# A streaming-encoder block on eight cores: merge and MLP three periods behind the front, attention as one stream

## The diff under test

The back of block m moves from period m+2 to period m+3 (`LAG = 3`). The attention of blocks 0 and 1 stays in periods 1 and 2; that of blocks 2 to 7 becomes one list that is strewn over periods 3 to 9 together. Waits that guard reused buffers follow the new distance. A few waits are new, all on SyncE but for the ones that change their condition, and one on GpSimd goes.

```diff
+LAG = 3
 def make_order():
     order = part("PRO", 0) + weave(part("AD", 0), part("X", 0))
-    for k in range(NN + 2):
+    attention = []
+    for k in range(NN + LAG):
...
-        if k >= 2:
-            m = k - 2
+        if k >= LAG:
+            m = k - LAG
             mw = part("M", m) + part("W", m, 0, 5)
...
             main += lat + weave(heads[:9] + heads[29:], part("AE", 0) + part("AG", 0))
+            heads = heads[9:29]
...
-            if k <= 1:
-                gla = weave(gla, heads if k == 0 else heads[9:29])
+            if k < LAG:
+                gla = weave(gla, heads)
             gla += part("GT", k)
-            if k >= 1:
-                gla += part("MH", k - 1)
+            if k >= LAG - 1:
+                gla += part("MH", k - LAG + 1)
...
-        if k == 1:
-            main = weave(main, cv[12:28])
-        if k == 2:
+        if 1 <= k < LAG:
+            main = weave(main, cv[12:28] if k == 1 else cv[28:42])
+        if k == LAG:
             last = max(i for i, e in enumerate(main) if e[0] == "M1")
-            main = weave(main[:last], cv[28:]) + main[last:]
-        order += spread(main, part("A", k - 1) if 1 <= k <= NN else [])
+            main = weave(main[:last], cv[42:]) + main[last:]
+
+        if k < LAG:
+            order += spread(main, part("A", k - 1) if k >= 1 else [])
+        elif k < NN + LAG - 1:
+            attention += main
+        else:
+            order += spread(attention, [e for n in range(LAG - 1, NN) for e in part("A", n)]) + main
     return order
...
@@ gla_q, and alike in gla_kv, alpha and the recurrence
-                    if n >= 2:
-                        act.wait_ge(*at("pe_ff", n - 2, 1, 7, 3))
+                    if n >= LAG:
+                        act.wait_ge(*at("pe_ff", n - LAG, 1, 7, 3))
...
@@ values, on GpSimd
-                        if n >= 5:
-                            pool.wait_ge(*at("P", 3, steps_of(3) - 1, 1))
...
@@ norm_store, on SyncE
+                    if u == 0 and n:
+                        for point in (("hts", n - 1), ("krs", n - 1), ("kst0", n - 1, 6), ("kst1", n - 1, 7), ("vst0", n - 1, 2), ("vst1", n - 1, 3), ("qst0", n - 1, 2), ("qst1", n - 1, 3)):
+                            sp.wait_ge(*at(*point))
@@ attention, on SyncE
+                            if n and p == 1:
+                                sp.wait_ge(*at("ots0", n - 1, 6))
+                                sp.wait_ge(*at("ots1", n - 1, 7))
@@ merge_head and merge_in, on SyncE
-                if n + 1 < NN:
-                    sp.wait_ge(*at("pe_dec", n + 1, 3))
+                if n + LAG - 1 < NN:
+                    sp.wait_ge(*at("pe_dec", n + LAG - 1, 3))
...
-                g = n + 1
+                g = n + LAG - 1
```

More of the change, by code:

```diff
@@ L167, in make_order @@
             main += gla
-        if k == NN:
-            main += part("MH", k - 1)
+        elif k - LAG + 1 < NN:
+            main += part("MH", k - LAG + 1)
         cv = part("CV", 0)
@@ L879, in row_norm @@
                             act.wait_ge(*at("cact"))
-                        if n >= 3:
-                            act.wait_ge(*at("pe_h", "h2", n - 3, 3))
+                        if n > LAG:
+                            act.wait_ge(*at("pe_h", "h2", n - 1 - LAG, 3))
                         A.activation(out=xn[:, tt, :], in_=x1[:, tt, :], func=AF.Square, scale=1.0 / 32, accum_out=ssx[:, tt:tt + 1]).then_inc(*sig("ssx", n, tt))
@@ L888, in row_norm2 @@
                     act.wait_ge(*at("x1", n, 1, tt))
-                    if n + 2 < NN:
-                        act.wait_ge(*at("pe_h", "h", n + 2, 3))
-                        act.wait_ge(*at("lat_act", n + 2, 3))
+                    if n + LAG < NN:
+                        act.wait_ge(*at("pe_h", "h", n + LAG, 3))
+                        act.wait_ge(*at("lat_act", n + LAG, 3))
                     if n:
@@ L912, in run @@
                                     act.wait_ge(*at("pe_f", n - 1, 31))
-                                act.wait_ge(*at("ogs", min(n + 1, NN - 1)))
+                                act.wait_ge(*at("ogs", min(n + LAG - 1, NN - 1)))
                             for k2 in range(2):
@@ L1226, in run @@
                                     dve.wait_ge(*at("pe_f", n - 1, 31))
-                                dve.wait_ge(*at("ogs", min(n + 1, NN - 1)))
+                                dve.wait_ge(*at("ogs", min(n + LAG - 1, NN - 1)))
                             for k2 in range(2):
@@ L1322, in alpha @@
                     dve.wait_ge(*at("cst2", "all"))
-                    if n >= 2:
-                        dve.wait_ge(*at("pe_ff", n - 2, 1, 7, 3))
+                    if n >= LAG:
+                        dve.wait_ge(*at("pe_ff", n - LAG, 1, 7, 3))
                     elif n:
@@ L1346, in gla_gate @@
                         dve.wait_ge(*at("ggt", n, tt, half))
-                        if n == 1:
-                            dve.wait_ge(*at("og", 0, 3, 3))
+                        if 1 <= n < LAG:
+                            dve.wait_ge(*at("og", n - 1, 3, 3))
                         X.scalar_tensor_tensor(out=sg[:, tt, 512 * half:512 * half + 512], in0=bt[i][:, :], scalar=1.0, in1=bank_f("gg", n, tt, half)[:, :], op0=ALU.add, op1=ALU.mult).then_inc(*sig("sg", n, tt, half))
@@ L1377, in recurrence @@
                         dve.wait_ge(*at("pe_ogT", n, tt))
-                        if n >= 2:
-                            dve.wait_ge(*at("pe_f", n - 2, 31))
+                        if n >= LAG:
+                            dve.wait_ge(*at("pe_f", n - LAG, 31))
                         if n:
@@ L1573, in merge @@
                                 pool.wait_ge(*at("mgy", n, cp, 3, k2))
-                                pool.wait_ge(*at("og", min(n + 1, NN - 1), 3, 3))
-                                if n == NN - 1:
+                                pool.wait_ge(*at("og", min(n + LAG - 1, NN - 1), 3, 3))
+                                if n > NN - LAG:
                                     pool.wait_ge(*at("pe_ff", n - 1, 1, 7, 3))
@@ L1707, in row_norm @@
                         for tt in range(NTT):
-                            if n >= 3:
-                                sp.wait_ge(*at(f"xst{tt}", n - 3))
+                            if n > LAG:
+                                sp.wait_ge(*at(f"xst{tt}", n - 1 - LAG))
                             Y.dma_start(out=x1[:, tt, :], in_=block_rows(n)[tt]).then_inc(*landed(f"xin{tt}", "X", n))
@@ L1763, in recurrence @@
                         sp.wait_ge(*at("ogT", n, NTT - 1, 1))
+                        if n:
+                            sp.wait_ge(*at("ogs", n - 1))
                         Y.dma_start(out=OG_s[n], in_=ogT[:]).then_inc(*landed("ogs", n))
@@ L1853, in merge_in @@
                 Y.dma_start(out=R1[:, 16:24, :], in_=OT_s[n]).then_inc(*landed("OTin", n))
-                if n + 3 - 1 < NN:
-                    sp.wait_ge(*at("xn", "h", n + 2, 3))
+                if n + LAG < NN:
+                    sp.wait_ge(*at("xn", "h", n + LAG, 3))
                 for tt in range(NTT):
```

## What the kernel has to compute

```python
h   = modulate(rms_norm(x, norm1_g), shift1, scale1)      # x: (16, 2048, 1024)
proj = h @ w_in                                           # split into GLA, MLA, merge gates
y_a = gla_branch(...)    # 4 heads, a state carried from chunk to chunk of 64 tokens
y_b = mla_branch(...)    # 16 heads of 96, block-causal softmax attention, then w_o
gate_a, gate_b = split(sigmoid(merge_logits + b_merge))
x   = x + gate1 * ((gate_a * y_a + gate_b * y_b) @ w_out)
h2  = modulate(rms_norm(x, norm2_g), shift2, scale2)
x   = x + gate2 * (square(relu(h2 @ w1)) @ w2)            # 1024 -> 4096 -> 1024
```

## Where the time went without the edit

| | us |
|---|---|
| median of 3 runs | 3683.1 (3680.7 to 3728.0) |
| the profiled execution, its time | 3698.6 |
| its span on the slowest core | 3697.3 |
| TensorE matmul busy | 2944.9 (80%) |
| ScalarE busy | 1650.6 (45%) |
| GpSimd busy | 1195.8 (32%) |
| VectorE busy | 972.4 (26%) |

### One profiled run, no edit

One profiled execution on the slowest core, in us unless ns is written; L12 is line 12 of the kernel. 1 busy time (PEld: TensorE's weight loads), 2 busy tenths in 40 slices (PEclk: granted clock), 3 DMA queues, 4 the chain that ended last, 5 costly groups with the idle time before them and its releaser, 6 DMA issues.

```text
span 3697.3 us, 51289 instructions; the slowest of 8 cores (3664.1 to 3697.3 us)
## 1 busy us (share of the span) xinstructions
PE 2944.9 (80%) x13720; PEld 1340.6 (36%) x13971; DVE 972.4 (26%) x1980; ACT 1650.6 (45%) x3152; POOL 1195.8 (32%) x1809
## 2 busy tenths in 40 slices
PE   4566757669977898779987798769977898899889
PEld 0222123234433443334433343334433443343344
DVE  2323233330244103430034303430244103210120
ACT  0313244235543565446753344345543565467521
POOL 1532152543126401453015531553126410141033
PEclk9667878879989999899998999889989999999999
DMA  9778847868553443634335354535453442544534
GB/s 192 134 127 165 202 102 153 194 133 193 171 171 106 136 141 126 201 110 146 120 130 181 111 172 166 179 104 157 162 171 105 134 142 105 195 126 129 176 123 137
DMA packets 298114, 547.89 MB, mean 148 GB/s; under 512 B 60299, under 2 KB 195696, under 8 KB 293360
## 3 DMA queue, kind: packets, MB, share of 16 engines
q1 hardware_dynamic: 240928, 508.77, 44.4%
q0 software_dynamic: 56912, 35.82, 8.3%
HBM read 495.27 MB, written 112.31 MB: 164 GB/s over the span
## 4 chain that ended last, share of the span: by engine, by line
PE 58%; issue 10%; DMA 9%; ACT 8%; POOL 8%; DVE 6%; SPq 1%; DVEq 0%; ACTq 0%; POOLq 0%; another core or an unknown queue 0%
PE ps_g L817 11%; PE ps_g L835 10%; PE ps_g L786 8%; PE ps_g L656 7%; PE ps_o L769 5%; PE ps_sc L758 5%; POOL sb_stat L1479 3%; ACT sb_P L1057 2%; DMA V_s<-sb_vst 2%; DMA K_s<-sb_kst 2%; PE ps_g L801 2%; DMA sb_gate_bc<-w_ada 1%; PE ps_g L526 1%; DVE sb_og L1361 1%; ACT sb_jnk L1039 1%
## 5 line engine op out<-in xcount | busy, mean ns | idle before, releaser
L1057 ACT ACTIVATE sb_P<-ps_sc,sb_rsk 128x512 bf16<-128x512 f32 (+3 forms) x1280 | 728.1, 621 | 538.3 <-PE ps_sc L758 440.8
L786 PE MATMUL ps_g<-sb_R,sb_slot 128*128 128x512 bf16 x1995 | 501.9, 400 | 88.4 <-DVE sb_vst L1289 31.7
L835 PE MATMUL ps_g<-sb_slot,sb_R 128*128 128x512 bf16 x2006 | 489.7, 379 | 2.4 <-ACT sb_P L1057 0.2
L817 PE MATMUL ps_g<-sb_h2T,sb_slot 128*128 128x512 bf16 x2002 | 463.3, 382 | 11.5 <-ACT sb_P L1057 7.2
L758 PE MATMUL ps_sc<-sb_QB,sb_KB 96*128 96x512 bf16 (+4 forms) x1280 | 362.0, 354 | 47.7 <-ACT sb_P L1057 45.1
L656 PE MATMUL ps_g<-sb_slot,sb_hT 128*128 128x512 bf16 x1243 | 342.7, 433 | 51.1 <-DVE sb_qb L1303 27.4
L1594 POOL TENSOR_TENSOR sb_R<-sb_bt 128x512 bf16<-128x512 f32 x256 | 265.4, 1039 | 338.7 <-ACT sb_bt L1085 333.6
L786 PEld LDWEIGHTS ps_g<-sb_R,sb_slot 128*128 128x128 bf16 x2048 | 201.8, 102 | 328.1 <-issue 134.1
L769 PE MATMUL ps_o<-sb_P,sb_VB 128*128 128x512 bf16 (+3 forms) x1238 | 315.2, 349 | 3.0 <-issue 0.5
L1477 POOL TENSOR_SCALAR sb_stat<-sb_stat 128x4 f32<-128x4 f32 (+2 forms) x256 | 61.6, 241 | 779.3 <-ACT sb_jnk L1039 471.1
L1605 POOL TENSOR_TENSOR sb_x<-sb_x,sb_bt 128x512 f32<-128x512 f32 x64 | 80.2, 1267 | 657.7 <-DVE sb_bt L1429 657.6
(11 more groups left out here) (180 smaller groups left out, 3420.5 us busy)
## 6 DMA issues: line engine op xcount, KB each, us to landing
sb_slot<-wt_s SPq DMA_DIRECT2D x500, 512.0 KB, 3.9
sb_x<-x SPq DMA_DIRECT2D x64, 512.0 KB, 10.8
sb_VB<-V_s SPq DMA_DIRECT2D x160, 192.0 KB, 4.3
sb_KB<-K_s SPq DMA_DIRECT2D x160, 128.0 KB, 4.6
wt_s<-mlp_w POOLq DMA_DIRECT2D x32, 512.0 KB, 10.3
out<-sb_x SPq DMA_DIRECT2D x32, 512.0 KB, 3.1
V_s<-sb_vst SPq DMA_DIRECT2D x32, 384.0 KB, 7.7
Q_s<-sb_qst SPq DMA_DIRECT2D x32, 384.0 KB, 3.8
```

The source lines that it names most:

```text
L786: ins = T.matmul(GB[bank][:, :], lhsT=w[:, kc, 128 * k2:128 * k2 + 128], rhs=src[:, kc, :], start=(kc == 0), stop=(kc == 7))
L817: ins = T.matmul(GB[bank][:, :], lhsT=w[:, kc, 128 * (f % 2):128 * (f % 2) + 128], rhs=h2T[:, kc, :], start=(kc == 0), stop=(kc == 7))
L835: ins = T.matmul(GB[bank][:, :], lhsT=R1[:, f, 128 * tt:128 * tt + 128], rhs=w[:, k, :], start=(f == 0), stop=(f == 31))
L1057: A.activation(out=PB[ab][s % 3][:, 0:w], in_=SC[ab][:, 0:w], func=AF.Exp, scale=rsk[:, b, kt, 2 * p + ab:2 * p + ab + 1]).then_inc(*sig(" ...
```

## A guess before measuring

TensorE, with gaps, was taken to bound the kernel from about 600 us. The new periods sum to 3129 us against 3097, 32 longer; less 10 for evenness, plus 3683, gives about 3705 us, 80% range 3635 to 3765.

## Timing with the edit

Change in run time: +1.6%.

The change made the kernel slower by 1.6%: the ratio to the kernel before is 1.0156, with a 95% interval of 1.0105 to 1.0206, which at 3683.1 us is 57 us (39 to 76). The profiled execution took 3754.1 us, against 3698.6 us before; a second one took 3735.4 us. Two more executions had a lower clock on one die and are left out here and in the ratio.

The account below looks back on a forecast made before the run.

Parts of the forecast that it names:

- TensorE's gaps come with the front's chain and hardly depend on what runs beside it: Periods with front, merge with MLP and attention: TensorE idles 67, 70, 70 and 63 us with 32, 64, 96 and 128 steps.
- Evenness buys little, some 10 us allowed: Attention evened out over the periods after the first: a step costs no more where there are many; some 10 us gained.
- The front-only period at 235 us, 152 busy and some 85 idle: First period from 600 us, with front, 64 steps and conversions: busy 340 less 188 for the back, idle some 85.
- Five full periods at 419 us: Five later periods with front, back and about 80 attention steps: between 407 and 432 us each, 2095 us together.
- Two with a back and 72 steps at 290 us each: Two later periods without a front: 219 us plus 72 steps at 0.98 us each, 580 us together.
- The last at 219: Last period, without front or attention steps: stays at 219 us.
- The start: New periods summed from 600 us, to 3129 us, against 3097 us from there to the end of the kernel before.
- That attention would flow on without draining and save 15 us a period, for 3615 us: Strongest opposing case: 15 us less idle in each of five full periods, first period 220 us; no separate chance given.

## Looking back

### Why the kernel is slower, and what of the prediction held

The cause is the eleventh period. The lag is the number of periods from a block's front (norm, heads, GLA and recurrence) to its back (merge, output projection and MLP). Over 8 blocks a lag of two periods has six periods in which a front and a back share TensorE; a lag of three has five, one more front alone and one more back alone. With the lag at three and attention placed period by period as before, the kernel took 1.0184 times as long (1.0162 to 1.0206); with the whole change it took 1.0156 times (1.0105 to 1.0206). With the changed program at lag 2, its list of units that of the kernel before, it took 3682.9 and 3692.9 us, the time of before. So the new waits on SyncE are not it, as far as they act at that distance.

What a shared period saves can be put in numbers, all of core 3. A front alone, with the 64 attention steps of its period moved elsewhere, took 220 us with TensorE idle for 91 of them; a back alone takes 205 to 207 us. Together that is 426 us. Period 5 of the kernel before, a full one with 32 steps, takes 364 us, and at the 0.87 us a step that the moved steps had cost it would be 336 without them: an estimate of 90 us less than the two apart. The change gave up one such pairing, the one of period 2. That pairing was worth less, since period 2 took 436 us with 64 steps where period 6, with as many, took 408: 160 us went, 207 came, 47 of the 54 us that core 3 lost between period 2 and the end. The other two periods without a front took 11 us more than before (544 for 533), with 16 steps more, and the five full ones only 4 us less, with 16 fewer.

Part of this is the weight conversions. Period 2 of the kernel before holds 24 of them; the changed kernel has 14 in its front-only period and 10 in period 3, the first full one. With the 14 moved into period 3 as well, period 3 went from 424 to 440 us and the front-only period from 276 to 272. At 16 us for 14 (an estimate from that one pair), the 24 account for some 27 us, about all by which period 2 is longer than period 6, and the 10 for some 11 us, which is most of what the 16 steps fewer should have saved the full periods.

The prediction had 3705 us, 22 us slower; it was 57 us, inside the stated range of 3635 to 3765 us. Point by point:

- **TensorE's gaps come with the front's chain and hardly depend on what runs beside it.** Right for the work that was moved: TensorE idled for 91 to 96 us in period 2 with attention and a back, with attention alone, and with neither. But the gap is no fixed term to which busy time adds. With each of the 128 score matmuls of that period issued twice, it kept its 276 us and the idle time fell from 93 to 79.
- **Evenness buys little, some 10 us allowed.** The allowance was wrong. With lag 2 and attention made even the kernel took 1.0062 times as long (1.0024 to 1.0100), and under lag 3 the even and the lumpy order can't be told apart. Steps do not cost more where there are many, they cost less: full periods of the kernel before take 368 us with 32 steps, 408 with 64, 428 and 444 with 96, and 460 with 128 (core 2). Going from 32 to 64 steps costs 40 us, from 96 to 128 it costs 16 to 32. So moving steps from a heavy period to a light one loses; why was not settled.
- **The front-only period at 235 us, 152 busy and some 85 idle.** This is the term that missed: it took 276. Its idle time was near (93 us), but its busy time was 183 us. The 152 came from subtracting a back's 188 busy us from the full period's 340. Busy time isn't conserved under such a subtraction. On core 3, where no record is missing, the same 756 matmuls of front and attention in period 2 took 142 us of TensorE's time before and 178 us after, and the granted clock of the period went from 0.89 to 0.79. The 128 score matmuls alone, in the kernel before and then in the one after:

```profile
core 3: us, PE busy (x) PEld busy (x), PEclk, DMA share, GB/s
604.00:1040.00 436.00, 34.95 (x128) 12.91 (x128) 0.89 0.69 165
```

```profile
604.00:880.00 276.00, 45.81 (x128) 13.29 (x128) 0.79 0.54 125
```

Inside the front-only period both levels of the clock stand side by side, at two groups of eight matmuls that project the queries of the GLA; the timeline of core 2, TensorE:

```profile
669.14 3.57 PE L656 MATMUL ps_g<-sb_hT,sb_slot 128*128 128x512 bf16 x8 [0.22 <-DVE sb_R L1338]
672.51 0.64 PE L767 MATMUL ps_sc<-sb_QB,sb_KB 96*128 96x512 bf16 x2
...
683.34 1.89 PE L656 MATMUL ps_g<-sb_hT,sb_slot 128*128 128x512 bf16 x8
```

The eight take 3.57 us in the first case, at a granted clock of 0.52, and 1.89 us in the second, at 1.00: the two levels, 1.2 and 2.4 GHz. The first came after a row of waits on ScalarE's exponentials and on VectorE, the second behind 6 us of matmuls without a gap. The Trainium skill, "TensorE: Matmul & The Clock Gate", section "What's actually happening", says that the throttled state is the default and activity releases it, and the trace agrees: 0.78 in this period of core 2, 0.91 to 0.95 in the ones with a back.

More busy time does not by itself explain a longer period, since 14 us more of it, from the doubled matmuls, cost nothing. So the form of the term was wrong too, a fixed gap plus busy time: the period follows a chain, and that the gap came out near its forecast is in part luck.

- **Five full periods at 419 us.** Near: 2112 us for 2095. **Two with a back and 72 steps at 290 us each:** 272 and 272, 36 us less in all. **The last at 219:** 209. The last two terms were forecast from rows that began the periods without a front 13 to 28 us early; from their first merge matmul the kernel before has 332 us with 128 steps and 205 with none.
- **The start.** The sum began at 600 us, but the front of period 2 begins its transposes at 615 us in the kernel before and at 612 in the one after (core 2), so the new periods were set against a stretch 12 us longer than theirs. With the other terms (+41 for period 2, +17, -36 and -10 for the later ones, +10 for the evenness that did not come) this closes the step from 22 to 56 us on core 2. That the misses partly cancel is luck.
- **That attention would flow on without draining and save 15 us a period, for 3615 us.** Wrong. The full periods idle for 65 to 79 us on core 2 before and for 68 to 77 us after.

Two other reasons for the long front-only period were tried. The amount of TensorE's work is not one: with 128 more matmuls in it the period stayed at 276 us. GpSimd's weight conversions are not one: with all 14 moved out it took 272 us. What is left is the chain of small steps between the engines. Its single links were not taken apart on the chip; the waits in period 2 of the kernel after, core 2, name some of them (who waited, for whom: us in total, times, longest):

```profile
...
PE ps_sc L767 <- ACT sb_P L1066: 29.0, 35, 4.4
POOL sb_stat L1512 <- DVE sb_stat L1292: 27.7, 5, 10.4
...
DVE sb_rt L1311 <- POOL sb_stat L1488: 25.6, 12, 4.0
...
ACT sb_Sbf L1039 <- DVE sb_S L1383: 21.9, 16, 5.0
...
DVE sb_S L1383 <- PE ps_g L720: 20.3, 6, 6.4
```

VectorE waits for GpSimd and GpSimd for VectorE in the heads' norms, and in the recurrence ScalarE waits for VectorE and VectorE for TensorE. No engine is busy for more than 183 of the 276 us. TensorE's matmuls are links of the chain too, at least 40% of its length in this period on core 2, and some of its groups of eight stand in it with 3.57 us. How much of the 276 us the lower clock is answerable for was not separated: the doubled matmuls raised the clock and added work at once.

### What to carry to other kernels

A deeper software pipeline pays its price at the ends: each period of lag turns one shared period into two unshared ones, and with only 8 blocks that price (54 us here) has to be earned back in the steady state, so first see whether the steady state has anything to give. A stage whose idle time stays when work beside it is taken away (91 to 96 us here) is the one to pair with the densest work: the back saved 160 us where it left and costs 207 us alone. When a stretch is made thinner, don't forecast its busy time by subtraction: what remains can run at a lower clock, and the same matmuls took 178 us here in place of 142. Fourteen conversions that cost 4 us at most beside a front alone cost 16 us in a full period, so it matters which period holds them. And cut both traces at the same marks before comparing stretches.

### What the runs showed of the hardware that was not expected

Redundant matmuls in the gaps cost their period no time. 128 more of up to 512 columns left period 2 at 276 us, added 14 us of busy time, and the granted clock rose from 0.79 to 0.83. Moving the 64 steps away, with 54 us of busy time, shortened the same period by 56 us and took its clock from 0.79 to 0.69: in that period real attention costs about what its matmuls take although TensorE is idle for a third of the time, and a copy of the same matmul does not. The difference between the two is that real steps also bring ScalarE's exponentials (151 us busy with them, 61 without) and TensorE's waits for them, which stand in line ahead of the heads; that this is the reason was not tried by itself.
